# LayerNorm gains and biases placed in PSUM by one-hot products, the last two LayerNorms on 128 partitions

### What does this kernel compute?

```python
def layer_norm(x, g, b):
    mu = jnp.mean(x, -1, keepdims=True)
    var = jnp.mean(jnp.square(x - mu), -1, keepdims=True)
    return (x - mu) * lax.rsqrt(var + LN_EPS) * g + b

def reference(x, ...):                       # x: (1, 512, 1024) float32
    for layer in range(2):
        f1 = swiglu(x, ffn_w_gate[layer, 0], ffn_w_up[layer, 0], ffn_w_down[layer, 0])
        x = layer_norm(alpha * x + 0.5 * f1, ln_g[layer, 0], ln_b[layer, 0])
        m = attention_group_mixer(x, ...) if layer == 0 else short_conv_mixer(x, ...)
        x = layer_norm(alpha * x + m, ln_g[layer, 1], ln_b[layer, 1])
        f2 = swiglu(x, ffn_w_gate[layer, 1], ffn_w_up[layer, 1], ffn_w_down[layer, 1])
        x = layer_norm(alpha * x + 0.5 * f2, ln_g[layer, 2], ln_b[layer, 2])
    return x
```

### What was edited?

The gains and biases of stages 1 to 5 come from the host as one table of 128 rows of 512 (20 rows used, the rest zero), loaded once. For each own LayerNorm, TensorE multiplies it by one-hot columns (`pick`), which puts a row on every token's partition in PSUM; VectorE reads gain and bias from there. In stages 4 and 5 the lower half of a row stays on partitions 0 to 63 and the upper half on 64 to 127, in one PSUM bank; each half's statistics are copied to the other. The turned tokens of stage 0 (`xT`) are laid out by tile, so that each tile's space comes free by itself, and the schedule of the weight buffers is changed to use that and one buffer more, in the place of `gb`. The last unit is loaded in two parts.

```diff
-MORE = 8
+MORE = 9
...
+        gains = place("gains", [P, HALF], F32, cst_at + 4 * C_MIXER + 4 * UNIT)
+        pick = place("pick", [P, 4, R], F32, cst_at + 4 * C_MIXER + 4 * UNIT + 2048)
+        pick_split = place("pick_split", [GAIN_ROWS, 2, P], F32, cst_at + 4 * C_MIXER + 4 * UNIT + 2048)
...
-        xT_hi = place("xT_hi", [P, KT, S], F32R)
-        xT_lo = place("xT_lo", [P, KT, S], F32R)
+        xT = place("xT", [P, TT, 2, KT, P], F32R)
...
-        y_high = place("y_high", [P, HALF], F32, tail_at)
...
-        Y_BANKS = {1: (2, 3), 2: (4, 5), 3: (4, 5), 4: (4, 5), 5: (4, 5)}
+        Y_BANKS = {1: (2, 3), 2: (4, 5), 3: (4, 5), 4: (4, 4), 5: (4, 4)}
+        GAIN_BANKS = {1: (0, 1, 4, 5), 2: (0, 1, 2, 3), 3: (0, 1, 2, 3), 4: (0, 1), 5: (0, 1)}
         TURN_BANK = 6
-        SPARE_BANK = 0
+        SPARE_BANK = 7
...
+                if u == UNITS - 1:
+                    for cut, part in zip(FIRST_CUTS, last_in):
+                        sp.dma_start(raw[s][:, cut], stream[u, :, cut]).then_inc(part, 16)
+                else:
+                    sp.dma_start(raw[s][:, 0:WIDTH[u]], stream[u, :, 0:WIDTH[u]]).then_inc(raw_full[s], 16)
...
+            sp.wait_ge(x_done, TT + 2 * OWN_STAGES)
             for half in range(2):
-                cut = slice(half * HALF, (half + 1) * HALF)
-                sp.wait_ge(x_done, TT + 2 * 4 + half + 1)
-                sp.dma_start(out[:, cut], xn[0:OWN, 0, cut]).then_inc(out_stored, 16)
+                sp.dma_start(out[:, half * HALF:(half + 1) * HALF],
+                             xn[half * OWN:(half + 1) * OWN, 0, 0:HALF]).then_inc(out_stored, 16)
...
+            def place_gains(k):
+
+                pe.wait_ge(pick_ready, k)
+                if k < SPLIT_STAGE:
+                    for j in (0, 2, 1, 3):
+                        pe.matmul(ps[0:R, GAIN_BANKS[k][j], :], pick[:, j, :], gains[:], start=True,
+                                  stop=True).then_inc(gains_placed, 1)
+                else:
+                    for j in range(2):
+                        pe.matmul(ps[:, GAIN_BANKS[k][j], :], pick_split[:, j, :], gains[0:GAIN_ROWS, :], start=True,
+                                  stop=True).then_inc(gains_placed, 1)
+
             def turn_own(k):
 
                 n = ROWS[k]
-
-                keep_clock(18 if n == R else 28)
+                place_gains(k)
+                keep_clock(2)
                 for kt in range(KT):
                     if kt == 4:
                         keep_clock(4)
@@ -618,6 +646,15 @@
                                       xn[0:n, 0, kt * P:(kt + 1) * P], ident[0:n, 0:n])
                     if kt % 4 == 3:
                         mm.then_inc(turned, 1)
+
+            def turn_split(k):
+
+                place_gains(k)
+                keep_clock(13)
+                pe.wait_ge(x_done, TT + 2 * k)
+                for kt in range(KT // 2):
+                    mm = pe.transpose(ps[:, TURN_BANK, kt * P:(kt + 1) * P], xn[:, 0, kt * P:(kt + 1) * P], ident)
+                mm.then_inc(turned, 2)
...
                 def down(i):
                     last = i == CHUNKS - 1
-                    w = wait_raw(d[i], 2)
+                    if last:
+                        place_gains(5)
+                        w = raw[RAW_SLOT[d[i]]][:].rearrange("p (k n) -> p k n", k=2)
+                    else:
+                        w = wait_raw(d[i], 2)
                     pe.wait_ge(hT_ready, 2 * CHUNKS + i + 1)
                     for f in range(2):
+                        if last:
+                            pe.wait_ge(last_in[f], 16)
                         for half in range(2):
                             mm = own_half(half, Y_BANKS[5][half], HALF, hT_own[i % 2][:, f, :],
                                           w[:, f, half * HALF:(half + 1) * HALF], i == 0 and f == 0, last and f == 1)
...
+                        if i == CHUNKS - 1:
+                            keep_clock(4)
                         gate_up(a[i], i, 0)
...
+                        if i == CHUNKS - 1:
+                            keep_clock(4)
                         gate_up(b[i], i, 4)
...
-            def copy_high(k):
-
-                act.wait_ge(y_done, 2 * TT + 2 * (k - 1) + 2)
-                act.activation(y_high[0:OWN, :], ps[OWN:P, Y_BANKS[k][1], :], ACT.Copy).then_inc(y_high_copied, 1)
+                                   ACT.Copy).then_inc(xT_hi_done, 1)
+
+            def move_high():
+
+                act.activation(xn[OWN:P, 0, 0:HALF], xn[0:OWN, 0, HALF:D], ACT.Copy).then_inc(high_moved, 1)
+
+            def swap_stats(k):
+
+                act.wait_ge(half_stats, k - SPLIT_STAGE + 1)
+                act.activation(stats[OWN:P, 1, :], stats[0:OWN, 0, :], ACT.Copy).then_inc(stats_swapped, 1)
+
+            def turn_split_copy(k):
+                act.wait_ge(turned, 4 * TT + 2 * k)
+                for half in range(2):
+                    act.activation(xo_own[:, 4 * half:4 * half + 4, :],
+                                   ps[:, TURN_BANK, :].rearrange("p (k h n) -> p h k n", k=4, h=2)[:, half, :, :],
+                                   ACT.Copy).then_inc(xT_ready, 1)
...
-                    if stage >= 4 and half == 1:
-
-                        dve.wait_ge(y_high_copied, stage - 3)
-                        y = y_high[rows_, :]
-                    else:
-                        dve.wait_ge(y_done, y0 + half + 1)
+                    dve.wait_ge(y_done, y0 + half + 1)
...
-            def norm_apply(n, rows_n, t, stage):
-                rows_ = slice(0, rows_n)
-                dve.wait_ge(gb_full, 32 * (stage + 1))
-                for cut in halves() if stage else [slice(0, D)]:
-                    step(dve.scalar_tensor_tensor(xn[rows_, t, cut], xn[rows_, t, cut], mean_var[rows_, 0:1],
-                                                  gb[rows_, 0, cut], ALU.subtract, ALU.mult))
-                    settle()
-                    dve.wait_ge(rstd_ready, n + 1)
-                    dve.scalar_tensor_tensor(xn[rows_, t, cut], xn[rows_, t, cut], rstd[rows_, :], gb[rows_, 1, cut],
-                                             ALU.mult, ALU.add).then_inc(x_done, 1)
-
             def close_own(k, scale):
+                rows_ = slice(0, ROWS[k])
                 norm_stats(TT + k - 1, ROWS[k], 0, Y_BANKS[k], scale, k)
-                norm_apply(TT + k - 1, ROWS[k], 0, k)
+                for half, cut in enumerate(halves()):
+                    dve.wait_ge(gains_placed, 4 * (k - 1) + half + 1)
+                    step(dve.scalar_tensor_tensor(xn[rows_, 0, cut], xn[rows_, 0, cut], mean_var[rows_, 0:1],
+                                                  ps[rows_, GAIN_BANKS[k][2 * half], :], ALU.subtract, ALU.mult))
+                settle()
+                dve.wait_ge(rstd_ready, TT + k)
+                for half, cut in enumerate(halves()):
+                    dve.wait_ge(gains_placed, 4 * (k - 1) + 2 + half + 1)
+                    dve.scalar_tensor_tensor(xn[rows_, 0, cut], xn[rows_, 0, cut], rstd[rows_, :],
+                                             ps[rows_, GAIN_BANKS[k][2 * half + 1], :], ALU.mult,
+                                             ALU.add).then_inc(x_done, 1)
+
+            def close_split(k, scale):
+
+                xs = xn[:, 0, 0:HALF]
+                placed = 4 * (SPLIT_STAGE - 1) + 2 * (k - SPLIT_STAGE)
+                dve.wait_ge(y_done, 2 * TT + 2 * k)
+                dve.wait_ge(high_moved, 1)
+                step(dve.scalar_tensor_tensor(xs, xs, ALPHA / scale, ps[:, Y_BANKS[k][0], :], ALU.mult, ALU.add))
+                settle()
+                dve.bn_stats(stats[:, 0, :], xs).then_inc(half_stats, 1)
+                dve.wait_ge(half_stats, k - SPLIT_STAGE + 1)
+                step(dve.tensor_copy(stats[0:OWN, 1, :], stats[OWN:P, 0, :]))
+                settle()
+                dve.wait_ge(stats_swapped, k - SPLIT_STAGE + 1)
+                step(dve.bn_aggr(mean_var[:], stats[:].rearrange("p a b -> p (a b)")))
+                settle()
+                dve.tensor_scalar(veps[:], mean_var[:, 1:2], LN_EPS / scale ** 2, None, ALU.add).then_inc(var_ready, 1)
+                dve.wait_ge(gains_placed, placed + 1)
+                step(dve.scalar_tensor_tensor(xs, xs, mean_var[:, 0:1], ps[:, GAIN_BANKS[k][0], :], ALU.subtract,
+                                              ALU.mult))
+                settle()
+                dve.wait_ge(rstd_ready, TT + k)
+                dve.wait_ge(gains_placed, placed + 2)
+                dve.scalar_tensor_tensor(xs, xs, rstd[:], ps[:, GAIN_BANKS[k][1], :], ALU.mult,
+                                         ALU.add).then_inc(x_done, 2)
...
-            def load_gb(stage, rows_n):
-                pool.dma_start(gb[0:rows_n, 0, :], ln_g[stage].partition_broadcast(rows_n)).then_inc(gb_full, 16)
-                pool.dma_start(gb[0:rows_n, 1, :], ln_b[stage].partition_broadcast(rows_n)).then_inc(gb_full, 16)
+            def pick_rows(k):
+
```

(111 more changed lines are left out.)

### What did one profiled run look like?

One profiled execution on the slowest core, in us unless ns is written; L12 is line 12 of the kernel. 1 busy time (PEld: TensorE's weight loads), 2 busy tenths in 40 slices (PEclk: granted clock), 3 DMA queues, 4 the chain that ended last, 5 costly groups with the idle time before them and its releaser, 6 DMA issues.

```text
span 844.8 us, 11615 instructions; the slowest of 8 cores (837.0 to 844.8 us)
## 1 busy us (share of the span) xinstructions
PE 823.4 (97%) x4944; PEld 636.4 (75%) x4944; DVE 570.5 (68%) x641; ACT 392.7 (46%) x420; POOL 23.3 (3%) x34
## 2 busy tenths in 40 slices
PE   7999999999999999999999999999999999999995
PEld 7999999999988888878778776555655556665552
DVE  3988888888744334796584459888888888761113
ACT  4655445455433223165452636777577775600000
POOL 0100000000000000111000000000000000000000
PEclk9999999999999999999999999999999999998887
DMA  8423332222375242158435699999999999999990
GB/s 261 156 97 109 131 112 100 100 101 100 126 248 212 100 137 74 50 136 290 142 107 170 204 340 332 343 343 345 333 331 343 347 340 322 346 347 326 338 333 23
DMA packets 27427, 183.71 MB, mean 217 GB/s; under 512 B 3356, under 2 KB 3484, under 8 KB 7152
## 3 DMA queue, kind: packets, MB, share of 16 engines
q1 hardware_dynamic: 26080, 178.92, 62.4%
q0 software_dynamic: 1296, 4.05, 1.7%
HBM read 182.70 MB, written 0.26 MB: 217 GB/s over the span
## 4 chain that ended last, share of the span: by engine, by line
PE 81%; issue 10%; DVE 6%; ACT 2%; POOL 1%; DMA 0%; POOLq 0%; DVEq 0%; ACTq 0%
PE ps L577 25%; PE ps L578 24%; PE ps L579 24%; DVE w_lo L1596 2%; PE ps L997 1%; PE ps L588 1%; PE ps L889 1%; PE ps L1065 1%; PE ps L654 1%; DVE stats L1637 1%; DVE xn L1634 1%; POOL rms L2165 0%; PE ps L912 0%; PE ps L1194 0%; DVE xn L1652 0%
## 5 line engine op out<-in xcount | busy, mean ns | idle before, releaser
L1596 DVE TENSOR_TENSOR w_lo<-raw_more,w_hi 128x2048 fp32r<-128x2048 f32 x41 | 93.9, 2291 | 13.8 <-ACT w_hi L1238 13.7
L1596 DVE TENSOR_TENSOR w_lo<-raw,w_hi 128x2048 fp32r<-128x2048 f32 (+2 forms) x37 | 80.6, 2178 | 22.9 <-ACT w_hi L1238 22.8
L577 PE MATMUL ps<-T_hi,left_hi 128*128 128x256 f32 x320 | 89.5, 280 | 1.0 <-issue 0.5
L578 PE MATMUL ps<-T_lo,left_hi 128*128 128x256 f32 x320 | 89.3, 279 | 0.0
L577 PE MATMUL ps<-w_hi,xo_hi 128*66 128x512 f32 x224 | 89.1, 398 | 0.0
L577 PE MATMUL ps<-B_hi,left_hi 128*128 128x256 f32 x304 | 85.9, 283 | 2.5 <-ACT B_full L1279 2.5
L578 PE MATMUL ps<-w_lo,xo_hi 128*66 128x512 f32 x224 | 88.3, 394 | 0.0
L579 PE MATMUL ps<-w_hi,xo_lo 128*66 128x512 f32 x224 | 88.0, 393 | 0.0
L578 PE MATMUL ps<-B_lo,left_hi 128*128 128x256 f32 x304 | 85.8, 282 | 0.0
L1238 ACT ACTIVATE w_hi<-raw_more 128x2048 fp32r<-128x2048 f32 x41 | 78.3, 1910 | 13.5 <-PE ps L579 13.5
L1238 ACT ACTIVATE w_hi<-raw 128x2048 fp32r<-128x2048 f32 (+2 forms) x37 | 67.3, 1821 | 31.8 <-PE ps L579 20.9
(11 more groups left out here) (258 smaller groups left out, 1668.8 us busy)
## 6 DMA issues: line engine op xcount, KB each, us to landing
raw<-stream SPq DMA_DIRECT2D x58, 1024.0 KB, 7.1
raw_more<-stream SPq DMA_DIRECT2D x56, 1024.0 KB, 16.0
raw_block<-stream SPq DMA_DIRECT2D x38, 1024.0 KB, 15.9
raw_freed<-stream SPq DMA_DIRECT2D x6, 1024.0 KB, 31.2
raw<-stream SPq DMA_DIRECT2D x6, 768.0 KB, 4.6
xn<-x_tokens SPq DMA_DIRECT2D x8, 512.0 KB, 7.1
raw<-stream SPq DMA_DIRECT2D x2, 512.0 KB, 9.2
cst<-shape_consts SPq DMA_DIRECT2D x1, 940.0 KB, 18.1
```

Of the source, the lines that this page charges most:

```text
L577: pe.matmul(dst, left[0], right[0], start=first, stop=False, **more)
L578: pe.matmul(dst, left[0], right[1], start=False, stop=False, **more)
L1596: dve.tensor_tensor(lo[:, cut], raw[RAW_SLOT[u]][:, cut], hi[:, cut], ALU.subtract).then_inc(lo_done(u)[0], 1)
```

### How long did it take before?

| what | us |
|---|---|
| median time (3 runs) | 847.36 |
| the profiled execution's own time | 846.6 |
| its span, slowest core (7) | 844.8 |
| span of core 0, core 1 | 837.0, 840.1 |
| granted clock, core 0 and core 7 | 0.994, 0.978 |
| PE busy, of the span | 823.4 |
| DVE busy, of the span | 570.5 |
| DMA, software queue (q0) | 4.05 MB |

### What was expected?

TensorE at clock 0.81 in the last FFN was taken to bound the slowest core, the weight stream close behind. 4.1 us saved and 4.9 added gave +0.8 us; leaning slightly faster on the clock, 846.5 us, range 838 to 851.

### Did it help?

Change in run time: -1.0%.

The changed kernel takes a median of 845.87 us in 20 runs (834.08 to 924.93), the kernel before 847.26 us in 20 (842.01 to 944.0). The ratio is 0.9899, 95% interval 0.9873 to 0.9925: within 2%, and 1.0% faster beyond its uncertainty. Ratio and median differ because the ratio leaves out executions in which a die ran clearly longer at a lower clock. Of the 20 executions of the changed kernel, 7 took 834 to 836 us, with all cores at a mean clock of 0.99 or more; 9 had cores 2 and 3 (two of them also 0 and 1) at about 0.98 and took 845 to 848; the other 4 took 869 to 925. The 10 that the ratio uses are the 7 and 3 of the 9.

What follows compares the result with a forecast made beforehand.

Steps and rivals of the forecast that it cites:

- The step that failed: Last FFN: TensorE at clock 0.81 bounds the slowest core; less DMA traffic helps only full-clock cores, which end earlier; no saving priced.
- the likeliest deviation: Last FFN: its granted clock may move either way from 0.81; at 1.00 its 50 us would take some 8 us less.
- The way from the LayerNorm of stage 4 to the first weight product of the last FFN: Before the last FFN: 13 fillers and two placing products replace 28 fillers; product starts near 759.7, not 761.70, 2.0 us saved.
- the last LayerNorm: At the kernel's end: the 6.5 us from 835.62 to 842.12 should shrink to about 4.4, 2.1 us saved.
- The root on GpSimd: Close before the last FFN: the root was kept at 1.0 us within VectorE's path of about 4.5 us.
- The LayerNorms of stages 1 to 3: Three earlier own LayerNorms: both gain passes precede the first bias pass, about 0.25 us later each, 0.8 us added.
- The eight filler products in the last chunk of the last FFN: Last chunk of the last FFN: eight fillers add 1.9 us, or 2.3 at the lower clock.
- The placing products ahead of the last down product: Before the last down product: two products take 2.3 us, less 0.5 us of TensorE idling, 1.8 us added.
- 0.8 us net added: Whole path: 4.1 us saved against 4.9 added, +0.8 us if the clock stays.
- One more weight buffer: Weight stream: one more 1 MB buffer, counted with the dropped broadcasts as help to cores that do not set the time.

### Why was the prediction right or wrong?

**The main cause.** The kernel became faster because it no longer loads gain and bias by broadcast while the weight stream runs at its limit. In the kernel before, the DMA engines are busy from about 475 us to the stream's end, at some 340 GB/s; whatever else they carry there moves the last weights back by about its own time. The kernel before with only the four loads of stages 2 to 5 taken out took 836.65 us against 846.06 (ratio 0.9892, interval 0.9873 to 0.9912), and the changed kernel with the loads of stages 1 to 5 put back, on the old buffer schedule, took 844.12 us in its one execution at full clock against 835.1 without them (on another chip), with 7.9 us of TensorE waits for weights on its slowest core. The whole change measured 0.9877 (0.9858 to 0.9896) beside that. All this is at full clock; how much of the result's 0.9899 is owed to it cannot be told, since the clocks of the kernel before are known there for one execution only.

**The time and the range.** The forecast was 846.5 us, 838 to 851, and the median came out at 845.87; but the executions that the ratio is made of moved by 1.0%, about 8.5 us, with 7 of the 10 at 834 to 836 us, below the range. The median sits in the range because 9 of its 20 executions had two or more cores at the lower clock in the last FFN, where the change gives about nothing. That the forecast met it is in part luck: with all cores at full clock the changed kernel takes 834 to 836.

**The step that failed.** The prediction said: "So less DMA traffic helps cores like core 0, which do not set the time." In the one trace that the prediction had, six cores ran the last FFN at a granted clock of 0.81 and never waited for weights there, and the two at 1.00 did wait, 3.9 and 5.1 us, and ended earlier. The step took that clock for the kernel's usual state. On the two chips of the experiments no execution compared had it, and the kernel before took 845.11 and 846.06 us at full clock: with 16 fillers for 28, and otherwise as before, its slowest core waited 10.1 us for weights. Both states of the kernel before end near 845 us, one bound by the clock and one by the stream, and the time alone doesn't tell them apart. The prediction never priced the loads: those of two stages took 4.1 us of DMA time in the last 165 us (2.5% of it, 1.05 MB), so those of four stages take 8.2, close to the 9.1 us that their removal brought.

**The clock.** The prediction called the clock of the last FFN the likeliest deviation, and it was: the changed kernel's cores ended at 829 to 834 us at full clock and at 842 to 846 at the lower one. It priced this at some 8 us, for 50 us at 0.81. In the trace of the kernel before, core 7 had 0.81 from 767 us to the end of its products at 835, 68 us, and the difference measured is 12 us (medians of the cores, 831.1 and 843.2).

**The path at stage 4 and at the end.** The way from the LayerNorm of stage 4 to the first weight product of the last FFN was forecast 2.0 us shorter, the last LayerNorm 2.1; the traces show 2.4 (8.2 to 5.8) and 2.8 (6.5 to 3.7). With 9 fillers more in the changed kernel, 2.1 us of TensorE work, it was 1.8 us slower, as it would be if that close is on its path at full clock, though the two intervals overlap. In the kernel before it is not: with 12 fillers fewer the first product came 1.2 us sooner, and the time stayed (ratio 0.9996, 0.9986 to 1.0006).

**The root on GpSimd.** GpSimd takes the inverse root of the variance, and the forecast kept its 1.0 us; it took 0.55 us after the change. The LayerNorms of stages 1 to 3 were forecast 0.25 us slower each and came out 0.2 us faster each: in stage 3, from VectorE's first pass to the first weight product, 7.0 us before (702.20 to 709.22), 6.8 after (703.88 to 710.67, core 7 before and core 0 after). The shorter root accounts for at least part of this, since VectorE no longer waits 0.54 us for it.

**What is added.** Placing means the one-hot products that put gain and bias into PSUM. The eight filler products in the last chunk of the last FFN: 1.9 us forecast; the traces show 1.1 us for each four, 2.2 in all. The placing products ahead of the last down product: from the turning of the last hidden tile to that product 0.8 us before (825.10 to 825.91, core 0) and 2.2 after (822.70 to 824.87), so 1.4 us against 1.8 forecast.

**The sum.** By rows, at full clock: 2.4 + 2.8 + 0.6 saved, 2.2 + 1.4 added, 2.2 us net saved, where 0.8 us net added was forecast. The runs bear out that it is small: the whole change is worth 10.4 us of 845 on one chip, the loads alone 9.1 of 846 on another, so 1.3 us is left, less than the intervals tell apart. The changed kernel with the loads put back, 844.12 us in one execution, is 1.9 us below the 846.06 of the kernel before. At the clock of 0.81, where TensorE and not the stream is the limit, the changed kernel's cores ended at 842.1 to 845.9 us in the 20 runs and those of the kernel before at 843.0 to 844.8 in its one profiled execution: no difference is seen there, which fits the forecast of +0.8 us and would fit a small gain as well.

**The buffer schedule.** One more weight buffer was counted as help to the stream. The change with the schedule of before took 835.1 us against 835.02: with the broadcast loads gone it gives no time, though it ends the stream about 3 us earlier (an estimate), because the stream no longer holds TensorE up. With the loads still there it was not run.

**What stays open.** Why some executions have cores at 0.81 in the last FFN and others none, and whether the change makes that rarer. In the trace before, the clock of core 7 fell at about 766 us, some 5 us after the last FFN's first product, with TensorE busy throughout; 7 of the 20 runs after were at full clock on all cores. None of the executions compared in the experiments had it, of either kernel, so nothing here separates chip from kernel. The Trainium skill, "TensorE: Matmul & The Clock Gate", Part 1, describes a peak-current limit that takes a whole die to 13/16 of 2.4 GHz, 0.81. The height agrees with the 0.81 granted on core 7 from 790 to 815 us. The whole die does not: in the kernel before, cores 0 and 1 had 1.00 there while cores 2 and 3 of the same die had 0.81, so here the measurement decides.

### What carries over to other kernels?

Where a stream of weights runs at the DMA limit up to the end, price every other transfer in that stretch by its DMA time and add it to the stream's end, however few bytes it has: 2.1 MB beside 106 MB were 9 us of 846 here. Before trusting "the engine is busy all the time", look at a core at full clock: an engine slowed by its clock hides that the data would come too late for a faster one. And time saved ahead of a stream-bound stretch is worth nothing until the stream itself ends earlier.

### What did the runs show of the hardware?

The root on GpSimd works on one column and waits for nothing but the variance, but its end follows VectorE's pass beside it. Timeline of stage 1's close, before and then after, core 7:

```profile
504.95 0.74 DVE L1648 SCALAR_TENSOR_TENSOR xn<-xn,mean_var,gb 66x512 f32<-66x512 f32 x1
505.12 1.00 POOL L2155 TENSOR_TENSOR rstd<-veps,half_neg 66x1 f32<-66x1 f32 x1 [62.21 <-DVE veps L1641]
```

```profile
504.14 1.39 DVE L1702 SCALAR_TENSOR_TENSOR xn<-xn,mean_var,ps 66x512 f32<-66x512 f32 x2
504.30 0.56 POOL L2241 TENSOR_TENSOR rstd<-veps,half_neg 66x1 f32<-66x1 f32 x1 [96.69 <-DVE veps L1694]
```

With both of VectorE's tensors in SBUF (`xn`, `gb`) the root takes 1.00 us and ends 0.43 us after the pass; with the gain in PSUM it takes 0.56 us and ends while the two passes still run. In stage 0, where `gb` is in SBUF in both kernels and a pass takes 1.28 us, the root takes 1.53 us in both. The Trainium skill, "SBUF — State Buffer", section "SBUF: two separate sides", says that a VectorE instruction with two SBUF inputs and a GpSimd instruction that reads SBUF lock a shared port pair against each other: the one that starts first has it for its whole length, and the other blocks. The three durations agree; with gain and bias read from PSUM the root took about 0.55 us in the LayerNorms of stages 1 to 5.

The two loads of a stage, 0.53 MB in all, broadcast to 64 partitions in stages 4 and 5, took 2.05 us of the time of all 16 DMA engines (2.5% of 165 us for two stages), that is 256 GB/s, where the stream moves 340.

After waits for weights TensorE's clock can fall to its lower level for a short time. In the kernel before with 16 fillers, core 3 waited 1.97 us to 824.62 us and its granted clock was 0.50 from 826 to 829 us; core 6 waited 1.97 us to 812.55 and had 0.50 from 814 to 817. In the changed kernel with the loads put back, core 5 waited 2.08 us to 812.56 and had 0.50 from 813 to 816. Other cores that waited as much in all kept 1.00 there, as core 2 of the first of these kernels with 10.2 us.
